# Position DFT of a Fourier branch: one 4096-point table, or rows and then columns

### Which function is being tuned?

```python
z = h @ w_in[l] + b_in[l]
q, k, v, u, g_a, g_b = jnp.split(z, split_pts, axis=-1)   # 512 each; gates 1024 each
...
y_na = _neighbourhood_attention(q, k, v, rpb[l]) @ w_na_out[l]
y_fn = _fourier_mix(u) @ w_fn_out[l] + b_fn_out[l]
merged = jax.nn.sigmoid(g_a) * y_na + jax.nn.sigmoid(g_b) * y_fn

def _fourier_mix(u):
    b, s, _ = u.shape
    uf = u.astype(jnp.float32).reshape(b, s, N_FOURIER_GROUPS, FOURIER_GROUP_DIM)   # 4 groups of 128
    y = jnp.fft.fft2(uf, axes=(1, 3), norm="ortho").real
    return y.reshape(b, s, FOURIER_WIDTH).astype(u.dtype)
```

### What does the change do?

The tokens are laid out column by column on the host, with the x of 256 halo tokens added at the end, so the own and the other half each hold whole columns of 32 rows. u is kept with tokens on partitions. After the projection blocks a loop of 16 steps does v of the own half and a 64-point DFT over rows (f, two matmuls each, two per step), whose result is written to HBM and read back as Bf. After attention, f_columns applies the DFT over columns with the twiddles in its table, a separate 128 x 128 table for each of 32 row frequencies, and f_channels the DFT over the 128 channels. The 32 blocks of the long table are gone. q, k and the attention output are written with a stride, so that attention keeps its row pairs. Wg takes another place in the arena and loads from the end of the attention scores; Wna and Wfn are both requested when f_columns is over.

```diff
-        uT = V(131 * KB, [128, 4, 4096], BF16)
+        u_own = V(131 * KB, [128, 16, 512], BF16)
+        u_oth = V(147 * KB, [128, 16, 512], BF16)
+        bu_bc = V(8 * KB, [128, 512], F32)
+        f1 = V(13 * KB, [128, 4, 128], BF16)
+        A_st = [V(163 * KB + i * KB, [128, 512], BF16) for i in range(8)]
...
-        Vt = V(14 * KB, [128, 32, 1024], BF16)
+        Bf = V(131 * KB, [128, 32, 512], BF16)
+        f2 = V(194 * KB, [128, 32, 128], BF16)
+        UT = V(14 * KB, [128, 4, 2, 2048], BF16)
         YT = V(78 * KB, [128, 4, 2048], BF16)
-        dtab = [V(179 * KB, [128, 2, 4, 512], BF16), V(187 * KB, [128, 2, 4, 512], BF16)]
-        Wg = V(131 * KB, [128, 8, 2048], BF16)
+        Wg = V(46 * KB, [128, 8, 2048], BF16)
         Wna = V(195 * KB, [128, 4, 1024], BF16)
 
...
-        ORDER = [0, 5, 1, 6, 2, 7, 3, 4]
+        ORDER = [0, 5, 1, 6, 2, 7, 3, 4, 8]
+
+        def n_tiles(Sx):
+            return 2 if Sx == 8 else 4
 
         def block_steps(bi):
 
 
             Sx = ORDER[bi]
-            nxt = ORDER[bi + 1] if bi + 1 < 8 else None
+            nxt = ORDER[bi + 1] if bi + 1 < 9 else None
             items = []
-            for idx in range(4):
-                items.append(("u", idx))
-                if Sx < 4:
-                    items.append(("q", idx))
-                if Sx < 5:
-                    items.append(("k", idx))
-                    if Sx < 4 or idx < 2:
-                        items.append(("v", idx))
+            if Sx < 4:
+                for idx in range(4):
+                    items += [("u", idx), ("q", idx), ("k", idx)]
+            elif Sx < 8:
+                items = [("u", idx) for idx in range(4)]
...
+            else:
+                items = [("k", 0), ("v", 0), ("k", 1), ("k", 2), ("v", 1), ("k", 3)]
...
+            for g in range(16):
+                yield ("v", 9, g)
+                yield ("f", 9, 2 * g)
+                yield ("f", 9, 2 * g + 1)
 
...
+                    if kind == "f":
+                        cg, half = idx // 2, idx % 2
+                        e.matmul(ps, lhsT=f1[:, half, :], rhs=u_own[:, cg, :], start=True, stop=False)
+                        ins = e.matmul(ps, lhsT=f1[:, 2 + half, :], rhs=u_oth[:, cg, :], start=False, stop=True)
+                    elif kind == "v" and Sx == 9:
+                        for kc in range(8):
+                            ins = e.matmul(ps, lhsT=hT_rp[:, kc, :, idx], rhs=Wqkvu[:, kc, 1024:1536],
+                                           start=(kc == 0), stop=(kc == 7))
...
-            for g in range(32):
-                if g >= 2:
-                    e.wait_ge(s_Vt_act if g % 2 == 0 else s_Vt_dve, g // 2)
-                for gq in range(4):
-                    ins = e.matmul(PS[g % 2][:, gq * 256:(gq + 1) * 256], lhsT=uT[:, gq, g * 128:(g + 1) * 128],
-                                   rhs=cs_t, start=True, stop=True)
-                ins.then_inc(s_V, 1)
-
-            for sb in range(4):
-                if sb >= 1:
-                    e.wait_ge(s_YT_act, 2 * sb)
-                    e.wait_ge(s_YT_dve, 2 * sb)
-                for sl in range(8):
-                    blk = sb * 8 + sl
-                    e.wait_ge(d_dft[blk % 2], 16 * (blk // 2 + 1))
-                    if sb == 0:
-                        e.wait_ge(s_Vt_act, 2 * sl + 2)
-                        e.wait_ge(s_Vt_dve, 2 * sl + 2)
-                    for ti in range(4):
-                        g = sl * 4 + ti
-                        for gq in range(4):
-                            e.matmul(bank(4 + gq), lhsT=Vt[:, g, gq * 256:gq * 256 + 128],
-                                     rhs=dtab[blk % 2][:, 0, ti, :], start=(g == 0), stop=False)
-                            ins = e.matmul(bank(4 + gq), lhsT=Vt[:, g, gq * 256 + 128:gq * 256 + 256],
-                                           rhs=dtab[blk % 2][:, 1, ti, :], start=False, stop=(g == 31))
-                    ins.then_inc(s_dft, 1)
+            e.wait_ge(d_f2, 16)
+
+            def f_columns(n):
+                gq, sg = n // 8, n % 8
+                if n < 8 and n % 2 == 0:
+                    e.wait_ge(d_B[n // 2], 16)
+                if n >= 4:
+                    e.wait_ge(s_UT_act if n % 2 == 0 else s_UT_dve, (n - 4) // 2 + 1)
+                ps = bank(n % 4).rearrange("p (a b) -> p a b", a=2)
+                for i in range(4):
+                    ins = e.matmul(ps[:, :, i * 64:(i + 1) * 64], lhsT=Bf[:, sg * 4 + i, gq * 128:(gq + 1) * 128],
+                                   rhs=f2[:, sg * 4 + i, :].rearrange("p (a b) -> p a b", a=2), start=(i == 0),
+                                   stop=(i == 3), skip_group_check=True)
+                ins.then_inc(s_f2, 1)
+
...
+            def f_channels(m):
+                gq, tb = m // 4, m % 4
+                if tb == 0:
+                    e.wait_ge(s_UT_act, 4 * (gq + 1))
+                    e.wait_ge(s_UT_dve, 4 * (gq + 1))
+                if m >= 4:
+                    e.wait_ge(s_YT_act if m % 2 == 0 else s_YT_dve, (m - 4) // 2 + 1)
+                cols = slice(tb * 512, (tb + 1) * 512)
+                e.matmul(bank(4 + m % 4), lhsT=cs_t[:, 0:128], rhs=UT[:, gq, 0, cols], start=True, stop=False)
+                e.matmul(bank(4 + m % 4), lhsT=cs_t[:, 128:256], rhs=UT[:, gq, 1, cols], start=False,
+                         stop=True).then_inc(s_fc, 1)
+
...
+            for gq in range(4):
+                for sg in range(8):
+                    f_columns(gq * 8 + sg)
+                    if gq >= 1 and sg % 2 == 1:
+                        f_channels((gq - 1) * 4 + sg // 2)
+            for m in range(12, 16):
+                f_channels(m)
 
...
+                        u_t = u_own[:, Sx * 4 + idx, :] if Sx < 4 else u_oth[:, (Sx - 4) * 4 + idx, :]
+                        e.tensor_tensor(out=u_t, in0=ps, in1=bu_bc, op=ALU.add).then_inc(s_proj_ev, 1)
+                    elif kind == "f":
+                        if idx == 0:
+                            e.wait_ge(s_xs, 34)
+                        if idx >= 8:
+                            e.wait_ge(d_A[idx % 8], 32 * (idx // 8))
+                        e.tensor_copy(out=A_st[idx % 8], in_=ps).then_inc(s_proj_ev, 1)
...
+                    if Sx == 8:
+                        dst = kT[:, idx[1], 2048:2304]
+                    else:
+                        dst = (qT if isq else kT)[:, idx[1], 0:2048].rearrange(
+                            "p (r c) -> p c r", c=128)[:, Sx * 32:(Sx + 1) * 32, :]
+                        z_v = z_v.rearrange("p (c r) -> p c r", r=16)
+                        r_v = r_v.rearrange("p (c r) -> p c r", r=16)
...
-                e.tensor_tensor(out=attT[:, :, lp * 128:(lp + 1) * 128], in0=tpa,
+                if lp == 0:
+                    for i in range(8):
+                        e.wait_ge(d_A[i], 128)
+                e.tensor_tensor(out=attT.rearrange("p h (c r) -> p h c r", r=16)[:, :, :, lp], in0=tpa,
                                 in1=bc(bin_pp[:, 8:12].unsqueeze(2), [128, 4, 128]), op=ALU.add).then_inc(s_attT, 1)
 
...
-            e.wait_ge(s_V, 32)
+            e.wait_ge(s_ada2_mm, 8)
+            e.dma_start(out=f2.rearrange("p a b -> p (a b)"), in_=f2_d).then_inc(d_f2, 16)
+            e.wait_ge(s_S, N_IT)
             for kc in range(8):
                 e.dma_start(out=Wg[:, kc, :], in_=win_v[:, kc, 2048:4096]).then_inc(d_Wg, 16)
-            e.wait_ge(s_ada2_mm, 8)
+            e.wait_ge(s_f2, 32)
             e.dma_start(out=Wna, in_=wna_d.rearrange("(a p) n -> p a n", p=128)).then_inc(d_Wna, 16)
-            e.wait_ge(s_dft, 32)
             e.dma_start(out=Wfn, in_=wfn_d.rearrange("(a p) n -> p a n", p=128)).then_inc(d_Wfn, 16)
...
-            e.wait_ge(s_PV, N_IT)
-            e.wait_ge(s_tpa, 16)
-            e.wait_ge(s_rec, 32)
-            e.wait_ge(s_ada2_mm, 8)
-            for blk in range(32):
-                if blk >= 2:
-                    e.wait_ge(s_dft, blk - 1)
-                e.dma_start(out=dtab[blk % 2].rearrange("p a b c -> p (a b c)"),
-                            in_=dft_d[blk]).then_inc(d_dft[blk % 2], 16)
-
-            e.wait_ge(s_dft, 32)
+            p = 0
+            for kind, Sx, idx in all_steps():
+                if kind in ("u", "q", "k", "v", "f"):
+                    p += 1
+                if kind == "f":
+                    c0 = (idx // 2) * 4 + (idx % 2) * 2
+                    e.wait_ge(s_proj_ev, p)
+                    for ri in range(2):
+                        e.dma_start(out=fscr_d[ri, c0:c0 + 2, :].rearrange("c (s n) -> (c s) n", n=512),
+                                    in_=A_st[idx % 8][ri * 64:(ri + 1) * 64, :]).then_inc(d_A[idx % 8], 16)
+            for i in range(8):
+                e.wait_ge(d_A[i], 128)
+            e.wait_ge(s_proj_mm, N_PROJ)
+            fscr_v = fscr_d.rearrange("r c (s n) -> (r c) s n", n=512)
+            for i in range(4):
```

(85 more changed lines are left out.)

147 lines of the change are left out of this document (83 added, 64 removed).

### What did one profiled run look like?

One profiled execution on the slowest core, in us unless ns is written; L12 is line 12 of the kernel. 1 busy time (PEld: TensorE's weight loads), 2 busy tenths in 40 slices (PEclk: granted clock), 3 DMA queues, 4 the chain that ended last, 5 costly groups with the idle time before them and its releaser, 6 DMA issues.

```text
span 1543.0 us, 18800 instructions; the slowest of 8 cores (1522.2 to 1543.0 us)
## 1 busy us (share of the span) xinstructions
PE 1305.6 (85%) x6772; PEld 615.0 (40%) x6772; DVE 558.2 (36%) x756; ACT 448.6 (29%) x713; POOL 179.9 (12%) x149
## 2 busy tenths in 40 slices
PE   2186876837788767999997999897999999999998
PEld 0132332324555533444443444344444444444443
DVE  0265666624554550000001222268333333333332
ACT  0365745645444440000001222265221121121110
POOL 2000000010000000000000434233501401400000
PEclk9697987975655578999998999998999999999988
DMA  9822222064332019443342100184603303200112
GB/s 148 172 68 69 72 65 82 15 91 67 55 56 45 12 55 209 145 161 139 137 163 55 42 28 14 41 216 156 161 1 55 110 0 55 82 1 0 55 55 109
DMA packets 43145, 125.98 MB, mean 82 GB/s; under 512 B 4656, under 2 KB 17200, under 8 KB 38960
## 3 DMA queue, kind: packets, MB, share of 16 engines
q1 hardware_dynamic: 21024, 89.26, 17.2%
q0 software_dynamic: 22032, 35.53, 14.8%
HBM read 151.91 MB, written 8.39 MB: 104 GB/s over the span
## 4 chain that ended last, share of the span: by engine, by line
PE 72%; DMA 8%; DVE 8%; ACT 6%; issue 5%; POOL 0%; DVEq 0%; ACTq 0%; POOLq 0%; SPq 0%
PE ps_all L548 15%; PE ps_all L530 15%; PE ps_all L457 7%; PE ps_all L459 7%; PE ps_all L367 5%; PE ps_all L476 4%; PE ps_all L392 4%; PE ps_all L479 4%; PE ps_all L416 2%; DMA arena<-w_ada 2%; DMA arena<-x 2%; PE ps_all L508 2%; PE ps_all L482 2%; PE ps_all L485 2%; PE ps_all L429 2%
## 5 line engine op out<-in xcount | busy, mean ns | idle before, releaser
L530 PE MATMUL ps_all<-arena 128*128 128x512 bf16 x1024 | 234.6, 384 | 3.7 <-DVE arena L851 2.3
L548 PE MATMUL ps_all<-arena 128*128 128x512 bf16 x1024 | 232.5, 390 | 0.0
L457 PE MATMUL ps_all<-arena 128*128 128x512 bf16 x512 | 197.0, 385 | 15.4 <-DMA arena<-dft 10.4
L459 PE MATMUL ps_all<-arena 128*128 128x512 bf16 x512 | 196.8, 384 | 0.0
L672 ACT ACTIVATE arena<-ps_all 128x512 f32<-128x512 f32 x128 | 76.4, 597 | 358.0 <-PE ps_all L530 357.1
L367 PE MATMUL ps_all<-arena 128*128 128x512 bf16 (+1 forms) x544 | 136.7, 410 | 39.1 <-DVE arena L722 39.1
L548 PEld LDWEIGHTS ps_all<-arena 128*128 128x128 bf16 x1024 | 102.3, 100 | 127.7 <-issue 29.5
L530 PEld LDWEIGHTS ps_all<-arena 128*128 128x128 bf16 x1024 | 95.7, 98 | 140.0 <-issue 49.1
L875 DVE SCALAR_TENSOR_TENSOR arena<-ps_all,arena 128x512 bf16<-128x512 f32 x128 | 88.5, 691 | 148.1 <-ACT arena L672 148.1
L888 DVE TENSOR_TENSOR arena<-ps_all,arena 128x1024 f32<-128x1024 f32 x64 | 78.4, 1225 | 149.2 <-PE ps_all L548 149.2
L612 ACT ACTIVATE arena<-ps_all 128x640 bf16<-128x640 f32 x128 | 89.3, 704 | 77.4 <-PE ps_all L392 67.0
(11 more groups left out here) (101 smaller groups left out, 1312.2 us busy)
## 6 DMA issues: line engine op xcount, KB each, us to landing
arena<-dft SPq DMA_DIRECT2D x32, 1024.0 KB, 5.9
arena<-x SPq DMA_DIRECT2D x48, 512.0 KB, 4.0
arena<-w SPq DMA_DIRECT2D x32, 512.0 KB, 3.9
arena<-w_ada POOLq DMA_DIRECT2D x12, 1024.0 KB, 10.1
arena<-w_in POOLq DMA_DIRECT2D x16, 512.0 KB, 24.5
arena<-w POOLq DMA_DIRECT2D x32, 256.0 KB, 8.9
out<-arena SPq DMA_DIRECT2D x16, 512.0 KB, 2.6
arena<-w_o SPq DMA_DIRECT2D x8, 512.0 KB, 3.7
```

What stands on the lines that cost most here:

```text
L457: e.matmul(bank(4 + gq), lhsT=Vt[:, g, gq * 256:gq * 256 + 128], rhs=dtab[blk % 2][:, 0, ti, :], start=(g == 0), stop=False)
L459: ins = e.matmul(bank(4 + gq), lhsT=Vt[:, g, gq * 256 + 128:gq * 256 + 256], rhs=dtab[blk % 2][:, 1, ti, :], start=False, stop=(g == 31))
L530: ins = e.matmul(bank(f % 2), lhsT=W1q[qt % 2][:, kc, fc * 128:(fc + 1) * 128], rhs=h2T[:, kc, tb * 512:(tb + 1) * 512], start=(kc == 0), ...
L548: ins = e.matmul(PS[2 + n % 2][:, half * 512:(half + 1) * 512], lhsT=aTq[i % 2][:, fc, tl * 128:(tl + 1) * 128], rhs=W2q[qt % 2][:, fc, ha ...
```

### How fast was the old version?

| | |
|---|---|
| time, median of 3 runs | 1534.12 us (1533.3 to 1534.37) |
| time of the profiled execution | 1544.93 us |
| its span, on the slowest core | 1543.0 us |
| TensorE matmul (PE) busy | 1305.6 us, 85% |
| TensorE weight load (PEld) busy, overlaps PE | 615.0 us, 40% |
| VectorE (DVE) busy | 558.2 us, 36% |
| ScalarE (ACT) busy | 448.6 us, 29% |
| GpSimd (POOL) busy | 179.9 us, 12% |
| mean granted TensorE clock by core | 0.873 to 0.898 |

### Did it help?

Change in run time: -8.5%.

The changed kernel takes 1405.8 us beside 1534.24 us: faster, with a ratio of 0.9153 and a 95% interval of 0.9137 to 0.917. The gain of 128 us is about two thirds of the 201 us that were forecast.

The account below looks back on a forecast made before the run. The prediction took the kernel to be bound by TensorE where the change acts. Its sum was 1534 - 241 (Fourier stretch) + 30 (projection) + 10 (Bf read back) = 1333 us, with a range of 1300 to 1368 us.

Parts of the forecast that it names:

- the Fourier stretch: From channel DFT to gate stage: 286 us become 45 us, set by weight loads, with about 25 us of work; 241 us saved.
- projection ends some 30 us later: Projection: row DFT 14 us, moved v 28 us less 20 us in its blocks, halo tiles and ninth block 8 us.
- a tail with the row DFT and v: Behind the projection blocks: 64 row DFT matmuls, 14 us, and v of the own half, 28 us.
- less 20 us for v: Projection blocks lose v's 28 us only in part, say 20 us, since they wait for VectorE and ScalarE too.
- plus 8 us for the halo tiles: Projection: two more halo tiles and a ninth block add 8 us.
- 10 us were forecast: Bias tables before attention: reading Bf back, four times 1 MB at 5.9 us, competes with their loads, 10 us more.
- The strongest way to a slower kernel: Projection and attention: strided writes, strided weight reads, small stores and re-reads cost over 241 us, to about 1560 us; slower 0.03.

### Why was the prediction right in direction and wrong in size?

**The gain itself was sized rightly.** The prediction put the Fourier stretch, 286 us with the long position table, at 45 us, set by the loads of the gate weights and not by the 25 us of work. It measures 37.8 us instead of 286.4 us on the median core, and on the profiled core the work ends 19 us after it began while the load of w_fn is waited for until 38 us. These 249 us, from 1024 matmuls of 512 columns that are no longer done, are the main cause of the measured gain of 128 us. The two late weights were requested only when the column matmuls were over, but the DMA engines were busy without a gap throughout (share 1.00, 173 GB/s, mostly the four times larger gate weight that was requested just ahead), so an earlier request within this stretch would by itself have gained little; none was tried.

**The step that failed is "projection ends some 30 us later".** Projection took 90 us more (334.1 us instead of 244.3 us). The term counted 42 us for a tail with the row DFT and v, and that is what the tail took, 42.2 us. All of the miss is in the projection blocks ahead of it: less 20 us for v and plus 8 us for the halo tiles they should have come to 232 us, and took 292 us. Two costs, together 66 us of projection, were missed, as the kernel with both undone shows (v back in the blocks, q and k written contiguously, which leaves out that attention needs another order of the tokens): its projection is 24 us longer than before the change, beside the 22 us of the term without its part for v, and the whole kernel takes 1330.6 us.

- *The scattered write of q and k was given no price.* The prediction named strided writes only as the way to a slower kernel, and set them aside because no row pointed that way; but no row could, since the kernel before had no such access. Writing 512 bf16 elements per partition in steps of 256 bytes took 2.52 us instead of 0.75 us, 32 times, on the engine that the blocks wait for. With that write alone made contiguous (the same work, another token order than attention reads) the blocks went from 292 to 254 us, and the kernel took 1367.2 us, 0.889 of the time before beside 0.915 for the whole change.
- *Taking v out of the blocks was counted as 20 us saved there; it cost 34 us.* v was taken to be work that only adds time. It also kept steps of q and k apart: without it, VectorE, ScalarE and TensorE wait for each other in turn, up to 5.2 us from one eviction to the next in the trace. With v alone put back, the kernel took 1350.0 us, 0.875 of the time before, and the blocks were 34 us shorter with 28 us more of matmuls in them (18 us shorter where the q and k write was contiguous too). Putting the second half of q and k (the normalization and its write) ahead of the projection in each step, with v still away, brought back 18 us of that; how the other 16 us divide between the remaining wait and the granted clock was not settled.

That this kernel, with both undone, comes near the forecast is partly luck: its tail, with the row DFT alone, took 31.6 us and not 14 us, since the evictions there wait some 10 us in all for stores to HBM, and its blocks took 236.3 us, 8 us less than before the change and not 8 us more, for a reason that stays open.

**Attention was forecast as unchanged, and took 13 us more.** The write of its output in steps of 32 bytes took 2.31 us instead of 0.68 us, 16 times; with that write alone contiguous the stage was back at 183.8 us, from 198.0 us, beside 184.6 us before.

**The bias tables took 11 us longer, and 10 us were forecast**, for reading the row DFT's result back while they load. Both the amount and the place agree. The read is very likely the cause, though it was not moved by itself: in the two kernels with v back in the blocks it was issued behind the last table on every core, and the tables took 33.0 and 33.4 us instead of 41.8 us, beside 30.4 us before.

The strongest way to a slower kernel thus held the right mechanism, strided writes, with the wrong weight: it was asked whether the stages could double, and not what a part of that would do to the sum. Its strided weight reads and small stores cost nothing in the tail with v, which took the time of its matmuls. The forecast 201 us, less 60 us of projection, 13 us of attention and 1 us of tables, and with 8 us more from the Fourier stretch, come to the 135 us by which the gate stage begins earlier on the median core (692.8 us instead of 827.6 us); the timed gain, on the slowest core and over all runs, is 128 us.

### What carries over to other kernels?

A change of layout that is meant for one stage writes its stride into another: price each access that becomes scattered on the engine that does it, above all writes, and when no row has one, put the uncertainty into the range instead of leaving it out. Where engines run their programs in order, a unit of plain work between two dependent ones is part of the schedule; before moving it, look in the timeline at what will stand next to what. And where a scatter is needed, try the loops the other way round: the same q and k write with runs of 32 neighbours took 1.11 us instead of 2.52 us.

### What did the runs show of the hardware that was not expected?

- VectorE, 128 x 512 elements with bf16 output: 0.75 us contiguous, 2.52 us with output steps of 256 bytes, 1.11 us with contiguous runs of 32 outputs and two fp32 inputs in steps of 64 bytes. From PSUM, a bf16 output in steps of 32 bytes took 2.31 us instead of 0.68 us, so the step of 32 bytes is nearly as dear as that of 256 bytes.
- TensorE's weight load from tokens 32 bytes apart took 144 ns instead of 98 ns, beside matmuls that hid it (line, form, count, busy us and mean ns, in the stretch of v and the row DFT behind the projection blocks of the changed kernel):

```profile
L387 PEld LDWEIGHTS ps_all<-arena 128*128 128x128 bf16 x128 | 18.4, 144 | 9.8
L383 PEld LDWEIGHTS ps_all<-arena 128*128 128x128 bf16 x32 | 3.1, 98 | 3.0
```

- The granted clock, a mean over its two levels of 1.2 and 2.4 GHz in these stretches, was lower where TensorE waited more. In the projection blocks it was 0.74 to 0.77 over the cores of the changed kernel, 0.84 or 0.85 with the q and k write contiguous and v still away, and 0.87 to 0.89 with v back; before the change it was 0.87 on four cores and 0.76 to 0.83 on the others, for the same work. In the stretch of v and the row DFT, where matmuls follow each other without a gap (TensorE is busy for 41.8 of 43 us), it was 1.00, the higher level; with the row DFT alone in it (23.9 of 33 us) 0.74.
